# Eight w_ada loads moved in among the expert gathers, and expert slots filled chunk by chunk, in an eight-core encoder layer

**Trace summary.** One profiled execution on the slowest core, in us unless ns is written; L12 is line 12 of the kernel. 1 busy time (PEld: TensorE's weight loads), 2 busy tenths in 40 slices (PEclk: granted clock), 3 DMA queues, 4 the chain that ended last, 5 costly groups with the idle time before them and its releaser, 6 DMA issues.

```text
span 966.9 us, 10155 instructions; the slowest of 8 cores (954.7 to 966.9 us)
## 1 busy us (share of the span) xinstructions
PE 674.0 (70%) x3440; PEld 330.6 (34%) x3440; DVE 311.2 (32%) x623; ACT 209.8 (22%) x419; POOL 180.2 (19%) x167
## 2 busy tenths in 40 slices
PE   0666678799898788997639924547253059999984
PEld 0321024466345441232223304446152046433221
DVE  4101001203041110002131789928899952000003
ACT  0620043101011010020021119887091001000000
POOL 4000000000000000000000318822144431455420
PEclk9985559779999888998957865677577555799997
DMA  8999999999999999999999999999687996699993
GB/s 248 349 334 346 342 347 332 342 345 335 339 341 335 333 348 339 331 344 343 340 336 346 340 333 325 343 345 339 225 248 251 320 345 216 207 335 341 322 340 106
DMA packets 46443, 306.41 MB, mean 317 GB/s; under 512 B 8513, under 2 KB 8513, under 8 KB 9307
## 3 DMA queue, kind: packets, MB, share of 16 engines
q1 hardware_dynamic: 25005, 181.17, 55.1%
q0 software_dynamic: 19712, 121.85, 37.7%
q10 hardware_dynamic: 1676, 2.75, 0.9%
HBM read 325.99 MB, written 0.52 MB: 338 GB/s over the span
## 4 chain that ended last, share of the span: by engine, by line
PE 35%; DMA 35%; DVE 11%; issue 9%; ACT 7%; SPq 1%; DVEq 1%; ACTq 0%; POOL 0%; POOLq 0%
DMA slot<-w_ada 22%; PE ps L1496 7%; PE ps L1222 7%; DMA slot<-w_in 6%; DMA gathered<-peer_v,index 5%; ACT hot L637 4%; DVE gathered L959 3%; PE ps L1145 3%; PE ps L1201 3%; PE ps L1484 3%; PE ps L1316 3%; DMA slot<-w_out 3%; PE ps L1204 2%; ACT hot L639 2%; PE ps L1158 2%
## 5 line engine op out<-in xcount | busy, mean ns | idle before, releaser
L493 POOL DMA_INDIRECT gathered<-peer_u,expert x64 | 97.9, 1529 | 644.5 <-issue 537.5
L1145 PE MATMUL ps<-slot,cond_pad 128*32 128x512 f32 x704 | 117.0, 777 | 70.9 <-DMA slot<-w_ada 70.9
L959 DVE SCALAR_TENSOR_TENSOR gathered<-gathered,u_twice 128x2048 f32<-128x2048 f32 x64 | 143.3, 2286 | 6.3 <-DVE junk L985 2.9
L1496 PE MATMUL ps<-gathered,w_slot 128*64 128x512 f32 x512 | 116.7, 602 | 5.3 <-DMA gathered<-peer_v,index 4.7
L501 POOL DMA_INDIRECT gathered<-peer_v,index x64 | 66.9, 1045 | 89.2 <-PE ps L1496 42.1
L1145 PEld LDWEIGHTS ps<-slot,cond_pad 128*32 128x32 f32 x704 | 20.9, 123 | 142.2 <-issue 141.4
L1496 PEld LDWEIGHTS ps<-gathered,w_slot 128*64 128x64 f32 x512 | 39.3, 138 | 83.4 <-issue 83.0
L637 ACT ACTIVATE hot<-iota,minus_id 128x128 f32<-128x128 f32 x176 | 53.2, 388 | 3.5 <-ACT hot L639 2.2
L700 DVE TENSOR_TENSOR mods<-ps,mods 128x512 f32<-128x512 f32 x6 | 4.2, 692 | 132.2 <-PE ps L1145 120.8
L1472 PE MATMUL ps<-hot_e,hot 128*128 128x128 f32 x128 | 21.2, 336 | 30.4 <-ACTq L640 23.4
L1101 DVE TENSOR_TENSOR z<-ps,g_row 128x512 f32<-128x512 f32 x2 | 1.4, 682 | 122.0 <-PE ps L1496 122.0
(11 more groups left out here) (291 smaller groups left out, 797.2 us busy)
## 6 DMA issues: line engine op xcount, KB each, us to landing
slot<-w_ada SPq DMA_DIRECT2D x88, 1024.0 KB, 22.2
slot<-w_in SPq DMA_DIRECT2D x44, 1024.0 KB, 22.9
slot<-w_out SPq DMA_DIRECT2D x16, 1024.0 KB, 27.4
slot<-w_q SPq DMA_DIRECT2D x16, 1024.0 KB, 32.7
gathered<-w_ada POOLq DMA_DIRECT2D x8, 1024.0 KB, 18.3
xn<-x_nat SPq DMA_DIRECT2D x4, 1024.0 KB, 13.5
slot<-w_kt SPq DMA_DIRECT2D x4, 1024.0 KB, 19.7
sk_t<-subkeys ACTq DMA_DIRECT2D x1, 1024.0 KB, 13.0
```

Of the source, the lines that this page charges most:

```text
L493: pool.indirect_dma_start(gathered[s][:, :], None, pu_d[:, :], bass.IndirectOffsetOnAxis(ap=expert[:, j:j + 1], axis=0)).then_inc(gathered ...
L959: dve.scalar_tensor_tensor(gathered[s][:, :], gathered[s][:, :], 1.0, u2_twice[:, :], ALU.mult, ALU.mult, accum_out=dots[:, j:j + 1]).then ...
L1145: mm = pe.matmul(ps[32 * c:32 * c + 32, ADA_BANK, :], cond_pad[:, k, :], w[:, c, :], start=k == 0, stop=k == KD - 1)
L1496: mm = pe.matmul(outs[c], w_slot[:, j, :], gathered[s][:, c * CH:(c + 1) * CH], start=j == 0, stop=j == CHUNKS - 1)
```

**Timings so far.**

- time, median of 3 runs: 972.74 us (970.86 to 974.9)
- the profiled execution's own time: 968.43 us
- its span, slowest core (core 2): 966.9 us
- spans of the 8 cores: 954.7 to 966.9 us
- busy: PE, DVE, ACT, POOL: 674.0, 311.2, 209.8, 180.2 us
- DMA over the span: 306.41 MB, mean 317 GB/s
- software queue (all gathers of peer_u, peer_v and the 8 w_ada blocks): 121.85 MB
- 64 dots on VectorE: 143.3 us, 2286 ns each, from 576.2 to 780.6 us
- sum over chunks on TensorE (L1496): 116.7 us, from 828.7 to 951.6 us
- POOL waited for the dots before it could gather peer_u again: 98.5 us, 20 times
- late w_ada block, issue to landing: 18.3 us median

**Task.**

```python
mod = cond @ w_ada[l] + b_ada[l]
sh1, sc1, g1, sh2, sc2, g2 = jnp.split(mod, 6, axis=-1)
...
u = _modulate(x, sh2, sc2)
y = _peer(u, ...)
x = _post_norm(ALPHA * x + g2[:, None, :] * y, ln2_w[l], ln2_b[l])

def _peer(u, wq, subkeys, pu, pv):          # 512 tokens, 8 heads, 16 experts a head
    ...                                     # product keys -> expert (T, 8, 16), gate
    act = jax.nn.gelu(jnp.einsum('pd,phkd->phk', xb, pu[eb]), approximate=False)
    return jnp.einsum('phk,phkd->pd', gbk * act, pv[eb])
```

**Modification.** The eight w_ada blocks are gathered among the columns of peer_u: one before each even column from 40 to 54. TensorE adds four of them among the look-ups and four among the groups that make the expert list, and none in the weight groups. Ranks are made behind dot 31 instead of 24, the look-ups start behind 33 (26), `place` stands behind 41 (34), and the expert list behind 52 (44). `place` now gives rank r the chunk r // 128 and the partition r % 128; before, chunk r % 64 and a scattered partition for r // 64. So the low chunks are full and the last ones hold no expert. The chunks are gathered and summed in the order of the reversed 6 bits of their numbers (0, 32, 16, 48, 8, 40, ...). `place` has fewer operations.

```diff
--- before.py
+++ after.py
@@ -136,10 +136,17 @@
 PICKS = PH // 2 * TOPK
 CHUNKS = PICKS
 BATCH = 16
-GATHERS = [("u", j) for j in range(PICKS)] + [("g2", k) for k in range(G2_FIRST, KD)] + [("v", c) for c in range(CHUNKS)]
+G2_AMONG = 40
+GATHERS = []
+for pick in range(PICKS):
+    if pick >= G2_AMONG and pick % 2 == 0 and G2_FIRST + (pick - G2_AMONG) // 2 < KD:
+        GATHERS.append(("g2", G2_FIRST + (pick - G2_AMONG) // 2))
+    GATHERS.append(("u", pick))
+CHUNK_ORDER = [sum((n >> b & 1) << 5 - b for b in range(6)) for n in range(CHUNKS)]
+GATHERS += [("v", c) for c in CHUNK_ORDER]
 GATHER = {name: n for n, name in enumerate(GATHERS)}
 G_SLOTS = 12
-AT_RANK, AT_LOOK, AT_PLACE, AT_HOT, AT_INDEX = 24, 26, 34, 36, 44
+AT_RANK, AT_LOOK, AT_PLACE, AT_HOT, AT_INDEX = 31, 33, 41, 43, 52
 LOOK_ORDER = list(range(12, 16)) + list(range(12))
 ROW_CHUNK = 8
 ROUND = float(2 ** 23)
@@ -272,7 +279,7 @@
         rank_t, minus_p, c_t, w_t = (small(n, [P, OWN]) for n in ("rank_t", "minus_p", "c_t", "w_t"))
         base_rank = small("base_rank", [P, 1])
         assert dedupe_at[0] <= V + 40 * KB
-        bits = at("bits", [P, 6, OWN], cand_at, U32)
+        bits = at("bits", [P, 2, OWN], cand_at, U32)
         index_f, index = at("index_f", [P, 3, CHUNKS], cand_at), at("index", [P, CHUNKS], hot_at, U32)
 
         p_w = at("p_w", [P, NT, 2, HT], PR)
@@ -485,7 +492,7 @@
                     k = GATHERS[n - G_SLOTS][1]
                     pool.wait_ge(ada_done, len(ADA)) if k == KD - 1 else pool.wait_ge(late_added, k - G2_FIRST + 1)
                 else:
-                    pool.wait_ge(summed, GATHERS[n - G_SLOTS][1] + 1)
+                    pool.wait_ge(summed, CHUNK_ORDER.index(GATHERS[n - G_SLOTS][1]) + 1)
                 if table == "u" and j // TOPK + 1 > waited:
                     waited = j // TOPK + 1
                     pool.wait_ge(picked, waited)
@@ -496,7 +503,7 @@
                 elif table == "g2":
                     pool.dma_start(gathered[s][:, :], ada_d[G2, j]).then_inc(gathered_in[s], 16)
                 else:
-                    if j == 0:
+                    if j == CHUNK_ORDER[0]:
                         pool.wait_ge(index_made, 1)
                     pool.indirect_dma_start(gathered[s][:, :], None, pv_d[:, :],
                                             bass.IndirectOffsetOnAxis(ap=index[:, j:j + 1], axis=0),
@@ -990,26 +997,15 @@
 
             def place():
 
-
-                r, c, q, x, y = (bits[:, i, :] for i in range(5))
+                r, c = (bits[:, i, :] for i in range(2))
                 order.mark(dve.scalar_tensor_tensor(e_t[:, :], minus_id[:, 0, :], float(NK), minus_id[:, 1, :], ALU.mult, ALU.add))
                 order.link(dve.tensor_copy(r, rank_t[:, :]))
-                order.mark(dve.tensor_scalar(c, r, CHUNKS - 1, None, ALU.bitwise_and))
-                order.link(dve.tensor_scalar(q, r, 6, None, ALU.logical_shift_right))
+                order.mark(dve.tensor_scalar(c, r, 7, None, ALU.logical_shift_right))
+                order.mark(dve.tensor_scalar(r, r, P - 1, None, ALU.bitwise_and))
+                order.settle()
                 order.mark(dve.tensor_copy(c_t[:, :], c))
-                order.mark(dve.tensor_scalar(r, q, 4, None, ALU.logical_shift_right))
-                order.link(dve.scalar_tensor_tensor(minus_p[:, :], c, 1.0, q, ALU.mult, ALU.add))
-                order.mark(dve.tensor_copy(x, minus_p[:, :]))
-                order.settle()
-                order.mark(dve.tensor_scalar(y, x, 8, None, ALU.bitwise_and))
-                order.mark(dve.tensor_scalar(x, x, 7, None, ALU.bitwise_and))
-                order.mark(dve.tensor_scalar(q, r, 4, None, ALU.bitwise_and))
-                order.mark(dve.tensor_scalar(r, r, 3, None, ALU.bitwise_and))
-                order.settle()
                 order.mark(dve.tensor_copy(minus_p[:, :], r))
                 order.settle()
-                for part, weight in ((y, 8.0), (x, 4.0), (q, 8.0)):
-                    order.link(dve.scalar_tensor_tensor(minus_p[:, :], part, weight, minus_p[:, :], ALU.mult, ALU.add))
                 order.link(dve.tensor_scalar(minus_p[:, :], minus_p[:, :], -1.0, None, ALU.mult))
                 dve.sem_inc(slot_made, 1)
 
@@ -1463,6 +1459,8 @@
                     t = g * LOOK + i
                     mm = pe.matmul(out[:, i * NK:(i + 1) * NK], hot_t[t // BATCH][:, t % BATCH, :], rank[:, :], start=True, stop=True)
                 finish(mm)
+                if n % 4 == 3:
+                    add_late_ada(G2_FIRST + n // 4)
             out = claim("slots")[:, 0:2 * CHUNKS]
             for g in range(OWN // GROUP):
                 pe.wait_ge(hot_p_made, g * GROUP // BATCH + 1)
@@ -1472,7 +1470,10 @@
                     mm = pe.matmul(out, hot[t // BATCH][:, t % BATCH, :], hot_e[g % 4][:, i, :], start=t == 0, stop=t == OWN - 1)
                 if g < OWN // GROUP - 1:
                     mm.then_inc(hot_e_used, 1)
-            finish(mm)
+                else:
+                    finish(mm)
+                if g % 2:
+                    add_late_ada(G2_FIRST + 4 + g // 2)
 
             pe.wait_ge(wgt_split, 1)
             finish(pe.matmul(claim("wt")[:, 0:OWN], split[:, 2, :], pair[:, :], start=True, stop=True))
@@ -1484,16 +1485,15 @@
                     mm = pe.matmul(out[:, i * CHUNKS:(i + 1) * CHUNKS], hot[t // BATCH][:, t % BATCH, :], hot_w[g % 2][:, i, :],
                                    start=True, stop=True)
                 finish(mm)
-                add_late_ada(G2_FIRST + g)
 
             pe.wait_ge(w_kept, OWN // GROUP)
             outs = [claim(f"y{c}")[i * OWN:(i + 1) * OWN, :] for i in range(2) for c in range(2)]
-            for j in range(CHUNKS):
-                n = GATHER[("v", j)]
+            for j, chunk in enumerate(CHUNK_ORDER):
+                n = GATHER[("v", chunk)]
                 s = n % G_SLOTS
                 pe.wait_ge(gathered_in[s], 16 * (n // G_SLOTS + 1))
                 for c in (0, 2, 1, 3):
-                    mm = pe.matmul(outs[c], w_slot[:, j, :], gathered[s][:, c * CH:(c + 1) * CH],
+                    mm = pe.matmul(outs[c], w_slot[:, chunk, :], gathered[s][:, c * CH:(c + 1) * CH],
                                    start=j == 0, stop=j == CHUNKS - 1)
                     if j == CHUNKS - 1 and c >= 2:
                         finish(mm)
```

**After the run.** The kernel now needs 1.5% less time.

The changed kernel takes 957.92 us (median of 4 runs, 956.46 to 959.4), against 972.41 us for the kernel before in the same session: a ratio of 0.985 (95% interval 0.982 to 0.987), or 14.5 us less. The spans of its cores are 950.5 to 955.9 us.

A forecast was written before the change was run, and what follows sets the result against it. VectorE was taken to bound the dots, then TensorE the weight groups; 9 us from the dots and 15 us from the weight groups gave -23 to -24 us from 972.7, 949 us; predicted 950 us, range 936 to 966 us.

The forecast's parts named there:

- dots that end 9 us earlier: In the dots: the last of 72 blocks lands near 769 us, so dots end near 772 instead of 781 us, -9 us.
- weight groups that are 15 us shorter: In the weight groups on TensorE: eight additions of 1.86 us leave them, -15 us.
- dots fill the wait: On VectorE in the dots: ranks seven dots later, 2.4 us each, fill the 16.8 us wait for the count.
- The strongest other side: TensorE stands at blocks among look-ups, VectorE starves, dots end near 797, peer_v comes slower: 979 us; chance of slower 0.07.
- The sum was forecast at 123 us: In the sum over chunks: starts near 804 instead of 829 us and still takes about 123 us.
- a low clock: In the sum on TensorE: starting earlier, it runs longer at the granted clock of 0.50, which costs about 10 us.
- peer_v land in time: In the sum: peer_v's 46.4 MB, 135 us at 343 GB/s, start near 769 us and fit.

**Why the prediction of 950 us held in its range and missed in one of its two gains.**

The forecast was a faster kernel, 950 us with a range of 936 to 966 us. It measured 957.92 us against 972.41 us, a ratio of 0.985. The direction held, and 14.5 of the 23 us forecast came. The forecast added up two gains: dots that end 9 us earlier, and weight groups that are 15 us shorter.

**The main cause of the gain is the later place of the rank steps.** Before, VectorE came to the ranks behind dot 24 and stood still until the experts were counted, 16.8 us on core 2 and 10.8 us in the median of the cores. Seven dots later the count is there. The kernel before, with only this line changed (ranks behind dot 31 instead of 24, and the steps behind it likewise), had no such wait, dots of 194.7 instead of 204.4 us and a ratio of 0.989, about three quarters of the whole change's gain. That step of the forecast, that dots fill the wait, was right.

**Moving the w_ada blocks moved time, and gave none that could be measured.** The step that eight additions of 1.86 us leave the weight groups, 15 us, was right to half a microsecond: they went from 44.0 to 29.5 us. When the changed kernel's groups were made 13.7 us longer again by doubled matmuls, with all else left, its time went to 974.36 us, 1.001 of the kernel before, so this stage does lie on the path. But the same blocks cost the dots as much. With the old fill of the chunks and the later ranks, the kernel took 962.78 us without and 962.63 us with the blocks moved, on the same chip. With the blocks put back behind peer_u, and the later ranks and the new fill kept, the dots took 189.3 us and the groups 44.0; with them moved it is 204.4 and 29.5 us. The sums of the two are 233.3 and 233.9 us, and the ratios 0.987 (0.978 to 0.995) and 0.985 (0.982 to 0.987).

**The term that failed is the end of the dots, forecast 9 us earlier.** On core 2 they ended at 778.6 us, where 780.6 was before and 772 was forecast; over the cores they took 204.4 us in both kernels, and as they began later in the changed kernel's trace, they ended later in the median, at 781.2 instead of 775.1 us. Nine us is about what the later ranks give when no block is moved (204.4 to 194.7 us): the blocks took it all back. The forecast did reckon that 72 blocks must land ahead of the last dot instead of 64, put the last landing at 769 us, from 36 blocks landed at 660 us and a rate of 343 GB/s, and let the dots end 3 us behind it. The 36 blocks were right: on core 2 the software queue had moved 37.6 MB by 660 us. The rate was too high. From 660 to 780 us the cores of the changed kernel moved 329 to 337 GB/s, at a busy share of 0.97 to 0.99, against 274 to 301 GB/s at 0.84 to 0.89 before. At the 337 GB/s of core 2 the other 36 blocks are there at 772 us, an estimate. And VectorE ended 6 us behind that, not 3, with little of it waiting for peer_u. The waits of this core from 560 us on:

```profile
DVE junk L992 <- PE ps L1460: 13.4, 3, 12.2
...
DVE gathered L966 <- DMA gathered<-peer_u,expert: 2.7, 4, 0.8
```

VectorE had stood still for 13.4 us for look-ups, and its last 11 dots, from 754.14 us on, followed each other without a gap. So two limits lie close together here, the transfers and the look-ups. With the four additions among the look-ups moved behind them, the wait for look-ups went from 14.6 to 0 us (median of the cores), the wait for peer_u rose from 5.0 to 13.1 us, and the dots took 200.7 instead of 204.4 us. Of the 15.1 us that the blocks added to the dots, then, some 11 stay when the look-ups do not wait, and at most some 4 are theirs. This is an estimate, as the cores of one kernel differ by more than 4 us in their dots.

**The strongest other side named in the forecast came about, in its first half.** It was that TensorE stands at blocks among the look-ups, so that VectorE starves and the time is 979 us. TensorE did stand at blocks for 27.8 us on the slowest core, 17.6 us of it at the first, and VectorE waited 14.6 us for look-ups in the median of the cores. The Trainium skill states in PSUM — Partial Sum Buffer, section Engine vs sequencer instructions, that TensorE's matmuls start and complete in program order; by that rule the look-ups can't pass a block that has not landed, and the trace agrees: their matmuls went on at 682.7 us, behind the addition that had waited until 680.8 us. It did not carry the time to 979 us, and only part of it was lost: with those additions moved behind the look-ups, VectorE waited 13.1 instead of 5.0 us for peer_u. Nor did peer_v, now in adjacent rows, come slower: from 840 to 920 us core 2 moved 336 GB/s in the changed kernel and 329 GB/s before.

**The sum was forecast at 123 us and took 124.2 us, but not for the reason given.** The forecast added 10 us for a low clock to 110 us of matmuls (64 chunks at 1.72 us), which makes 120 and not 123 us. The granted clock in fact rose earlier: on core 2 it was 1.00 from 820 to 840 us, 0.71 before. There the first 34 chunks (272 matmuls) took 62 us in both kernels, 4 us more than at 1.72 us each, so that the low clock cost at most 4 us. The other 30 took 62 to 63 us, 2.1 us a chunk and 11 us more; in the changed kernel TensorE waited 8.6 us for peer_v on this core. The forecast also had peer_v land in time, as its transfers start near 769 us. But with 12 slots full the transfers of core 2 fell to 31 GB/s from 800 to 820 us, before the sum had freed any, and the earlier prefetch did not shorten the sum.

**Fill and order of the chunks gave little, and not in the sum.** Put alone into the kernel before, they gave a ratio of 0.995 (0.991 to 0.999). With the 0.989 of the later ranks this multiplies to 0.984, the whole change's ratio within its interval, without any share of the moved blocks (an estimate, as it takes the two to be independent). What the trace shows is a shorter `place` on VectorE, 4.0 to 1.5 us; the sum was 2.4 us longer, and its waits for peer_v went from 4.2 to 8.9 us. The three stages together were as long as before, so what made up the half per cent is open.

Open also: the dots of the profiled executions started at 570.9 us before and from 573.9 to 579.3 us in all others, with the same program ahead of them. The three stages lose 11.7 us and the medians of the times differ by 14.5 us; the two profiled executions differ by only 10.0 us (968.43 and 958.39 us), as the one of the kernel before was 4 us faster than its median. Where those 4 us went no trace here shows. That the blocks could not have been moved as they are with the ranks left behind dot 24 is only argued: look-up 8 would then wait for a block whose slot is freed by dot 31, and dot 31 would stand behind look-up 8. It wasn't tried.

**What to carry to other kernels.**

When two parts of a change act on the same stretch, ask what it looks like after the first part, and price the second against that: here the later ranks alone already brought the transfers from 220 to 333 GB/s (680 to 700 us, core 2), and no idle time of the transfers was left for eight more blocks. Work taken out of a stage that TensorE bounds is a gain only if the data it needs doesn't have to pass the transfers ahead of something else on the path; here 14.5 us left the weight groups and 15 us came back in the dots. And a prefetch into a fixed number of slots can end with all slots full and the queue almost idle before the consumer starts, as here from 800 to 820 us; what counts then is when the consumer starts.

**What the runs showed of the hardware that was not expected.**

The granted clock of TensorE reached its upper level sooner in the changed kernel, and the sum was no shorter for it. On core 2 the weight groups began at 784.8 us before and at 782.8 us after, and the sum at 828.8 and 812.3 us. Before, the granted clock was 0.50 from 740 to 820 us and 0.71 from 820 to 840 us; in the changed kernel, where TensorE still had list groups and blocks to do at 0.80 from 740 to 760 us, it was 0.50 from 760 to 800 us, 0.58 from 800 to 820 us and 1.00 from 820 to 840 us. The other cores show the same: 0.97 to 1.00 from 820 to 840 us, where 0.71 to 0.95 was before. The sum took 124.2 us over the cores all the same (121.4 before); on core 2 its second half took 2.1 us a chunk in both kernels, where a chunk of the first half took 1.72 us at the full clock.
